# Scale columns made in the projection, their rows laid out in the pooling stage, first projection weights loaded during modulation

**Profiler page.** One profiled execution on the slowest core, in us unless ns is written; L12 is line 12 of the kernel. 1 busy time (PEld: TensorE's weight loads), 2 busy tenths in 40 slices (PEclk: granted clock), 3 DMA queues, 4 the chain that ended last, 5 costly groups with the idle time before them and its releaser, 6 DMA issues. The chain is left out here.

```text
span 6158.7 us, 86806 instructions
## 1 busy us (share of the span) xinstructions
PE 5368.3 (87%) x26015; PEld 4319.4 (70%) x26016; DVE 3376.4 (55%) x5696; ACT 2249.6 (37%) x3785; POOL 637.5 (10%) x680
## 2 busy tenths in 40 slices
PE   8899999678888869895999998999999889999980
PEld 4789988456666657684777876777777767877770
DVE  3452000267767754364565568565556685565565
ACT  5111111167767720132332345243334453333232
POOL 0000000012212000032000001010000010000005
PEclk9999999789999989897999999999999999999995
DMA  6212121256446233453464469474546795545458
GB/s 222 71 70 76 67 75 70 86 174 219 132 132 216 106 123 118 151 142 119 141 211 142 158 215 329 135 242 148 190 135 231 235 337 172 173 153 193 140 177 276
DMA packets 702730, 1001.54 MB, mean 163 GB/s; under 512 B 36544, under 2 KB 541485, under 8 KB 692563
## 3 DMA queue, kind: packets, MB, share of 16 engines
q1 hardware_dynamic: 639732, 750.95, 36.6%
q0 software_dynamic: 62816, 248.31, 12.7%
HBM read 763.14 MB, written 235.98 MB: 162 GB/s over the span
## 5 line engine op out<-in xcount | busy, mean ns | idle before, releaser
L1989 DVE TENSOR_TENSOR x_wl<-x_raw,x_wh 128x2048 fp32r<-128x2048 f32 x444 | 1009.1, 2288 | 300.6 <-ACT x_wh L1912 300.2
L2159 PE MATMUL x_psb<-x_wh,x_xh 128*128 128x512 f32 x2592 | 1044.2, 403 | 35.2 <-issue 22.9
L1912 ACT CAST x_wh<-x_raw 128x2048 fp32r<-128x2048 f32 x444 | 842.5, 1911 | 587.8 <-PE x_psb L2162 381.9
L2162 PE MATMUL x_psb<-x_wh,x_xl 128*128 128x512 f32 x2592 | 1022.6, 395 | 0.0
L2161 PE MATMUL x_psb<-x_wl,x_xh 128*128 128x512 f32 x2268 | 895.3, 395 | 0.0
L2159 PEld LDWEIGHTS x_psb<-x_wh,x_xh 128*128 128x128 f32 x2592 | 494.0, 191 | 146.7 <-issue 21.1
L2162 PEld LDWEIGHTS x_psb<-x_wh,x_xl 128*128 128x128 f32 x2592 | 493.4, 190 | 107.4
L2159 PE MATMUL x_psb<-x_wh,x_ah 128*128 128x512 f32 x1296 | 539.6, 416 | 20.7 <-DVE x_al L2015 16.8
L2162 PE MATMUL x_psb<-x_wh,x_al 128*128 128x512 f32 x1296 | 522.0, 403 | 0.0
L2161 PEld LDWEIGHTS x_psb<-x_wl,x_xh 128*128 128x128 f32 x2268 | 433.7, 191 | 85.5
L980 DVE TENSOR_REDUCE t_mx<-t_pss 128x1 f32<-128x512 f32 (+3 forms) x640 | 381.1, 609 | 197.1 <-PE t_pss L1036 108.8
(11 more groups left out here) (332 smaller groups left out, 8982.4 us busy)
## 6 DMA issues: line engine op xcount, KB each, us to landing
x_raw<-in_w_gate_up SPq DMA_DIRECT2D x592, 512.0 KB, 5.2
x_raw<-in_w_down SPq DMA_DIRECT2D x296, 512.0 KB, 5.0
y_d<-t_blank SPq DMA_DIRECT2D x8, 12288.0 KB, 47.8
y_d<-x_y SPq DMA_DIRECT2D x162, 256.0 KB, 2.4
x_brow<-in_b_gate_up POOLq DMA_DIRECT2D x37, 1024.0 KB, 5.9
zt_d<-j_z SPq DMA_DIRECT2D x144, 256.0 KB, 2.1
wm<-in_w_mod SPq DMA_DIRECT2D x24, 1024.0 KB, 5.7
j_raw<-in_w_in POOLq DMA_DIRECT2D x22, 1024.0 KB, 6.4
```

Source lines behind the costliest of these rows:

```text
L1912: nc.scalar.copy(wh[i % RAW][:, :, :], raw[:, i % RAW]).then_inc(whi, 1)
L1989: nc.vector.tensor_tensor(wl[i % RAW][:, :, :], raw[:, i % RAW], wh[i % RAW][:, :, :].bitcast(F32), ALU.subtract).then_inc(wlo, 1)
L2159: nc.tensor.matmul(out, still, wk, start=(k == 0), stop=False)
L2162: ins = nc.tensor.matmul(out, low[:, k, t], wk, start=False, stop=False)
```

**Timings so far.**

| what | value |
|---|---|
| median of three runs | 6143.18 us (6142.52 to 6146.22) |
| the profiled execution's own time; its span | 6160.27 us; 6158.7 us |
| TensorE busy, share of the span | 5368.3 us, 87% |
| VectorE, ScalarE, GpSimd busy | 55%, 37%, 10% |
| the 32 matmuls of L306 and the four copies of L357 | 156.39 to 167.38 us |
| first matmul of the projection (L609) | at 180.91 us |
| granted clock 155 to 170, 170 to 181, 181 to 190, 190 to 200 us | 0.73, 0.50, 0.72, 1.00 |
| granted clock in all of 200 to 1153 us | 1.00 |
| TensorE busy 181 to 1100 us | all of it |
| first matmul of the pooling stage (L733) | at 1170.45 us |
| `w_wh` high part in the pooling stage (ScalarE, L688) | 1158.18 us, for 0.62 us |

**Task.**

```python
mod = (c_act @ w_mod[l] + b_mod[l])[:, None, :]
shift_m, scale_m, gate_m, shift_f, scale_f, gate_f = jnp.split(mod, N_MOD, axis=-1)
u = rms_norm(x, g_pre_mix[l]) * (1.0 + scale_m) + shift_m
z = u @ w_in[l]                       # 2048 x 1024 @ 1024 x 5632
q, k, v, p, ga, gp = jnp.split(z, splits, axis=-1)
...
y_pool = multiscale_pool(p, w_pool_group[l], pool_scale[l]) @ w_pool_branch[l]
...
x = x + gate_m * rms_norm(mix_out, g_post_mix[l])
u = rms_norm(x, g_pre_ffn[l]) * (1.0 + scale_f) + shift_f
f = routed_experts(u, w_router[l], ...)      # top 4 of 32 experts
x = x + gate_f * rms_norm(f, g_post_ffn[l])
```

**Change tried.** The making of `gcol`, of the second `shift` and of the second `gain` goes from the end of `modulate` to VectorE's part of `project`, behind its first split. The 32 matmuls, the four copies and the store to `outgain_d` go to `pool_mix`, with PSUM and SBUF of their own; there the matmuls stand ahead of TensorE's other work and the copies behind ScalarE's L688. The buffer `j_raw` is allocated around both stages. In `modulate` four small buffers (`brow`, `bcol`, `lamv`, `lprod`) lie inside it, and GpSimd issues its first load once the store of `bcol` has landed.

```diff
--- before.py
+++ after.py
@@ -153,20 +153,18 @@
         u = sb("m_u", [P, 2, KD, P])
         junk = sb("m_junk", [P, D], BF16)
         vrow = sb("vrow", [P, P])
-        bcol = sb("bcol", [P, BANK])
-        brow = sb("brow", [P, 4, P])
-        lamv = sb("lamv", [1, 4, HD])
-        lprod = sb("lprod", [1, 2, HD])
+        brow = g.jraw[:, 0:2].rearrange("p k (a c) -> p (k a) c", c=P)
+        bcol = g.jraw[:, 2:4].rearrange("p k n -> p (k n)")
+        lamv = g.jraw[0:1, 4, :].rearrange("p (n c) -> p n c", c=HD)
+        lprod = g.jraw[0:1, 5, 0:2 * HD].rearrange("p (n c) -> p n c", c=HD)
         lsum = sb("lsum", [1, 4])
         ones1 = sb("ones1", [1, P])
         csil = sb("csil", [P, KD])
-        mod = sb("mod", [P, 6 * KD])
+        mod = g.mod
         modrow = sb("modrow", [1, 2, W])
-        gcol = sb("gcol", [P, 4, KD])
         rms = sb("m_rms", [P, NT])
         posi = sb("posi", [P, NT], I32)
         posf = sb("posf", [P, NT])
-        outgain = wm[0:1, 0:2].rearrange("p a k n -> p (a k n)").rearrange("p (n d) -> p n d", n=4)
         HT = NT // 2
         rot = u[:, :, :, :].rearrange("p a k c -> p (a k) c").rearrange("p (t v) c -> p t v c", v=2)
         trigs = x[:, XR - 1].rearrange("p (n t c) -> p n t c", t=NT, c=HALF)
@@ -182,10 +180,9 @@
         sig, csil_ready = sem("m_sig"), sem("m_csil")
         dlink, plink = sem("m_dlink"), sem("m_plink")
         lam_sum, lam_exp, lam_one, lam_ps = sem("m_ls"), sem("m_le"), sem("m_lone"), sem("m_lps")
-        bps, bread, gains_ready, gain_ps, trig, sines = (sem("m_bps"), sem("m_bread"), sem("m_gr"), sem("m_gps"),
-                                                         sem("m_trig"), sem("m_sines"))
+        bps, bread, trig, sines = sem("m_bps"), sem("m_bread"), sem("m_trig"), sem("m_sines")
         bias_done, row_out, cols_done, cols_read = sem("m_bd"), sem("m_rowout"), sem("m_cols"), sem("m_cread")
-        gain_out, kept = sem("m_go"), sem("m_kept")
+        kept = sem("m_kept")
         rot_set, rot_ready, rot_ps, rot_copied = sem("m_rset"), sem("m_rr"), sem("m_rps"), sem("m_rc")
         squared, mean, rooted, scaled = sem("m_sq"), sem("m_mean"), sem("m_root"), sem("m_scaled")
         turned, u_ready, lo_done, adjusted = sem("m_turned"), sem("m_uready"), sem("m_lo"), sem("m_adj")
@@ -217,10 +214,8 @@
                     sp.wait_ge(wused, j - RING + 1)
                 sp.dma_start(wm[:, j % RING], w_mod[:, :, j * W:(j + 1) * W]).then_inc(wloaded[j % RING], 16)
             sp.wait_ge(bias_done, 1)
-            sp.dma_start(g.bcol_d, bcol[:, :]).then_inc(kept, 16)
-            sp.wait_ge(gain_out, 4)
-            sp.dma_start(g.outgain_d, outgain.rearrange("p n d -> p (n d)")).then_inc(kept, 16)
-            sp.wait_ge(kept, 32)
+            sp.dma_start(g.bcol_d, bcol).then_inc(kept, 16)
+            sp.wait_ge(kept, 16)
 
         @block.gpsimd
         def _(pool):
@@ -238,6 +233,9 @@
                 if t >= XR:
                     pool.wait_ge(turned, t - XR + 1)
                 nc.gpsimd.dma_start(x[:, t % XR], xd[t]).then_inc(xin[t % XR], 16)
+            pool.wait_ge(kept, 16)
+            nc.gpsimd.dma_start(g.jraw[:, :, :], a.w_in[0].rearrange("(k p) n -> p k n", p=P)[:, :, 0:COLS]
+                                ).then_inc(g.jloaded, 16)
 
         @block.tensor
         def _(pe):
@@ -295,16 +293,6 @@
                 if 0 <= j - TU < NT:
                     turn(j - TU)
             columns(NCH - 1)
-            pe.wait_ge(gains_ready, 1)
-            pe.wait_ge(u_ready, NT)
-            for n in range(4):
-
-                if n >= 2:
-                    pe.wait_ge(gain_out, n - 1)
-                for k in range(KD):
-                    out = psw[0:1, k // 4, (k % 4) * P:(k % 4 + 1) * P] if n % 2 == 0 else pst[0:1, 0, k, :]
-                    last = nc.tensor.matmul(out, gcol[:, n, k:k + 1], g.ident[:, :], start=True, stop=True)
-                last.then_inc(gain_ps, 1)
 
         @block.scalar
         def _(act):
@@ -351,10 +339,6 @@
                     root(j - SQ - 1)
                 if 0 <= j - EV < NT:
                     shape(j - EV)
-            for n in range(4):
-                act.wait_ge(gain_ps, n + 1)
-                rows = (psw[0:1, :, :].rearrange("p b c -> p (b c)"), pst[0:1, 0].rearrange("p k c -> p (k c)"))[n % 2]
-                nc.scalar.copy(outgain[0:1, n], rows).then_inc(gain_out, 1)
 
         @block.vector
         def _(dve):
@@ -456,15 +440,6 @@
 
             dve.wait_ge(cols_done, NCH)
             link(nc.vector.tensor_tensor(mod[:, 2 * KD:], psm[:, 2 * KD:6 * KD], g.vcol[:, R_BMOD + 2 * KD:R_BMOD + 6 * KD], ALU.add))
-            m = 3 * KD
-            link(nc.vector.tensor_tensor(gcol[:, 0, :], mod[:, 2 * KD:3 * KD], g.vcol[:, R_GPOST:R_GPOST + KD], ALU.mult))
-            link(nc.vector.tensor_copy(g.shift[:, 1, :], mod[:, m:m + KD]))
-            link(nc.vector.scalar_tensor_tensor(out=g.gain[:, 1, :], in0=mod[:, m + KD:m + 2 * KD], scalar=1.0,
-                                                in1=g.vcol[:, R_GFPRE:R_GFPRE + KD], op0=ALU.add, op1=ALU.mult))
-            link(nc.vector.tensor_tensor(gcol[:, 1, :], mod[:, m + 2 * KD:m + 3 * KD],
-                                         g.vcol[:, R_GFPOST:R_GFPOST + KD], ALU.mult))
-            link(nc.vector.tensor_copy(gcol[:, 2, :], g.gain[:, 1, :]))
-            nc.vector.tensor_copy(gcol[:, 3, :], g.shift[:, 1, :]).then_inc(gains_ready, 1)
 
 
 COLS = 2 * P
@@ -490,13 +465,13 @@
     with ExitStack() as ctx:
         sb, ps, sem = allocators(nc, ctx)
         RING = 4
-        raw = sb("j_raw", [P, KD, COLS])
+        raw = g.jraw
         wh = [sb(f"j_wh{i}", [P, KD, COLS], F32R) for i in range(2)]
         wl = [sb(f"j_wl{i}", [P, KD, COLS], F32R) for i in range(2)]
         z = sb("j_z", [P, RING, BANK])
         swap = sb("j_swap", [P, 2, BANK])
         psz = ps("j_psz", [P, RING, BANK])
-        wloaded, hi_done, lo_done = sem("j_w"), sem("j_hi"), sem("j_lo")
+        wloaded, hi_done, lo_done, glink = g.jloaded, sem("j_hi"), sem("j_lo"), sem("j_glink")
         made, copied, roped, dlink = sem("j_made"), sem("j_copied"), sem("j_roped"), sem("j_dlink")
         stored = [sem(f"j_st{i}") for i in range(RING)]
         block = ctx.enter_context(nc.Block())
@@ -518,7 +493,6 @@
 
         @block.gpsimd
         def _(pool):
-            nc.gpsimd.dma_start(raw[:, :, :], w[:, :, 0:COLS]).then_inc(wloaded, 16)
             with pool.Fori(1, BLOCKS) as b:
                 pool.wait_ge(lo_done, b)
                 nc.gpsimd.dma_start(raw[:, :, :], w[:, :, ds(b * COLS, COLS)]).then_inc(wloaded, 16)
@@ -563,6 +537,17 @@
                                         ALU.subtract).then_inc(lo_done, 1)
 
             split_lo(1, 0)
+
+            link = Link(dve, glink)
+            mod, m = g.mod, 3 * KD
+            link(nc.vector.tensor_tensor(g.gcol[:, 0, :], mod[:, 2 * KD:3 * KD], g.vcol[:, R_GPOST:R_GPOST + KD], ALU.mult))
+            link(nc.vector.tensor_copy(g.shift[:, 1, :], mod[:, m:m + KD]))
+            link(nc.vector.scalar_tensor_tensor(out=g.gain[:, 1, :], in0=mod[:, m + KD:m + 2 * KD], scalar=1.0,
+                                                in1=g.vcol[:, R_GFPRE:R_GFPRE + KD], op0=ALU.add, op1=ALU.mult))
+            link(nc.vector.tensor_tensor(g.gcol[:, 1, :], mod[:, m + 2 * KD:m + 3 * KD],
+                                         g.vcol[:, R_GFPOST:R_GFPOST + KD], ALU.mult))
+            link(nc.vector.tensor_copy(g.gcol[:, 2, :], g.gain[:, 1, :]))
+            link(nc.vector.tensor_copy(g.gcol[:, 3, :], g.shift[:, 1, :]))
 
             def body(kind, b, slot, unit, last):
                 for n, (m, t) in enumerate(units_of(kind)):
@@ -650,10 +635,13 @@
         wh = sb("w_wh", [P, PG, P], F32R)
         wl = sb("w_wl", [P, PG, P], F32R)
         y = sb("w_y", [P, 2, T])
+        outgain = sb("w_outgain", [1, 4, D])
         psy = ps("w_ps", [P, 4, BANK])
+        psg = ps("w_psg", [1, 2, D])
         ploaded, wloaded = [sem("w_pl0"), sem("w_pl1")], sem("w_wl")
         cleared, wsplit, dlink, mixed = sem("w_clr"), sem("w_ws"), sem("w_dl"), sem("w_mix")
         hi_done, lo_done, made, left = sem("w_hi"), sem("w_lo"), sem("w_made"), sem("w_left")
+        gain_ps, gain_out, kept = sem("w_gps"), sem("w_gout"), sem("w_kept")
         wlow, stored, table = sem("w_wlow"), [sem("w_st0"), sem("w_st1")], sem("w_tab")
         block = ctx.enter_context(nc.Block())
         p_row = 2 * QKW + VW
@@ -668,10 +656,13 @@
                 if q >= 1:
                     sp.wait_ge(left, 4 * q)
                     sp.dma_start(g.yt_d[(q - 1) * P:q * P, :], y[:, (q - 1) % 2, :]).then_inc(stored[(q - 1) % 2], 16)
+            sp.wait_ge(gain_out, 4)
+            sp.dma_start(g.outgain_d, outgain[:, :, :].rearrange("p n d -> p (n d)")).then_inc(kept, 16)
             sp.wait_ge(left, 4 * PG)
             sp.dma_start(g.yt_d[(PG - 1) * P:PG * P, :], y[:, (PG - 1) % 2, :]).then_inc(stored[(PG - 1) % 2], 16)
```

(15 more changed lines are left out.)

**After the run.** Run time stayed within half a per cent, down by 0.3%.

| | kernel before | changed kernel |
|---|---|---|
| median of ten runs | 6143.38 us (6137.82 to 6152.15) | 6125.99 us (6117.69 to 6132.69) |
| profiled execution's span | 6158.7 us | 6121.5 us |
| TensorE busy | 5368.3 us | 5347.6 us |

The ratio is 0.997, with a 95% interval of 0.9962 to 0.9978: the change takes 17.4 us off, somewhere between 14 and 23. The two spans differ by 37.2 us, over twice as much, so the two traces can't simply be subtracted.

What follows compares the result with a forecast made beforehand. It took a chain of single steps between modulation and projection, not TensorE or DMA bandwidth, as the bound where the change acts. 6143.2 - 18.5 + 0.5 = 6125.2 us; predicted 6125, range 6117 to 6134.

Steps and rivals of the forecast that it cites:

- What bounds it: a chain of single steps, not TensorE or DMA bandwidth: Between modulation and projection: single steps across the barrier, from `mod` at 155.11 us to the first projection matmul at 180.91.
- The early load is done well before `mod`: In modulation: after the small `bcol` store, the 1 MB load, 5.9 us from issue to cast, ends well before 155 us.
- The first matmul comes 18.5 us earlier: At the projection's start: barrier, table load, cast and low part remain, putting the first matmul near 162.4 us, 18.5 earlier.
- The gain passes through the projection whole: In the projection: TensorE fills it from the first matmul, so all 18.5 us should pass through; 1.2 GHz start expected again.
- The pooling stage costs 0.5 us because ScalarE, busy with four copies, may be late for the first high part: In the pooling stage: ScalarE, in order behind four copies, may start up to 1.5 us late; counted as 0.5 us.
- The way to no gain: Load late behind `bcol`, pooling layout delaying the high part by 11 us, experts clock falling a little more: about 6145 us.

**Why the prediction was right.**

The main cause of the 17.4 us (6143.38 to 6125.99) is the shorter chain between the end of modulation and the first matmul of the projection: 25.80 us in the trace before, 6.87 in the trace after, 18.93 less. With the early weight load undone alone the chain took 11.83 us and the kernel 6132.95; with the layout of the rows put back alone it took 20.74 us and the kernel 6137.62; with both undone and only the new buffer placement kept it took 25.03 us and the kernel 6146.45, which is the time of the kernel before (6149.28 on that chip, ratio 0.9996, 0.9987 to 1.0005). The whole change gave 6125.64 there. Against the kernel with the new placement alone, moving the layout took 13.5 us off the time (13.20 off the chain) and loading early 8.8 (4.29 off the chain).

- **What bounds it: a chain of single steps, not TensorE or DMA bandwidth.** Right. In the kernel before, TensorE stood idle for 14.57 us until the first low part of the weights was there, and the transfers were idle for most of the stretch from 141 to 171 us.
- **The early load is done well before `mod`.** Right: it was issued at 137.15 us, behind the store of `bcol`, which shares its buffer, and the last byte moved by 142.5, over 9 us ahead of `mod` at 151.88. After the barrier ScalarE goes from its table load straight to the rounding, with no wait for the weights.
- **The first matmul comes 18.5 us earlier.** Right, 18.93 from the end of `mod`. The parts are 12.27 us of layout, 1.60 us of waiting for the late 16 KB store, and 5.06 us of weight load. The prediction allowed 0.4 us for gaps between the steps and 1.3 for the barrier; the trace has 0.19 and 1.21. Its terms add up to 162.3 us where it wrote 162.4, so the remaining chain was put 0.4 us too long, 7.3 us for 6.87.
- **The gain passes through the projection whole.** Right: it took 974.19 us before and 973.69 after, and 973.3 to 974.5 in the other four traces, with TensorE filled. It starts at 1.2 GHz in both kernels, as said: the granted clock was 0.50 from 158.7 to 162.8 us after the change and from 180.9 to 186.1 us before, and TensorE had been idle for over 10 us ahead of its first matmul in both.
- **The pooling stage costs 0.5 us because ScalarE, busy with four copies, may be late for the first high part.** The step that missed. ScalarE was not late; it waited another 1.82 us for VectorE after the last copy. The term was 1.15 us in place of 0.5 in these two traces (first pooling matmul 16.50 us into the stage against 15.35) and 0.8 on average over six. It came in ahead of ScalarE's work: the stage's weights were ready 0.8 to 1.1 us later in all three traces with the layout there than in the three without. Why stays open: 32 small matmuls and an instruction transfer of 0.02 MB stood beside the loads in just these three, and the two were not told apart. The error is too small to show in the time.
- **The way to no gain (a late load, a full 11 us in the pooling stage, a lower clock for the experts).** None of the three happened. TensorE spent 184 us of the experts stage at 1.2 GHz before and 150 after. That is no effect of the change either: over six traces the stage took 3133.8 to 3155.9 us with 131 to 184 us at 1.2 GHz, and both ends of the range belong to the old order of work. So the 14.4 us by which it shrank between the first two traces are not owed to the edit.

The sum by the traces is 18.93 less 1.15, which is 17.8 us; measured are 17.4 (interval 14 to 23) in one session and 23.6 (13 to 28) in the other. That the forecast of 6125.2 us lies 0.8 from the measured 6125.99 is therefore luck beyond what the steps can promise: the gain of the chain was put 0.4 us too small and the cost in the pooling stage up to 0.65 too small, two errors that cancel in part, and the measurement is no sharper than 5 us. One thing stays open: the early load alone gained 11.7 us, or 8.8 against the kernel with the same buffers, and the chain explains only 4.3 to 5.1 of it. The intervals of the single kernels are some 6 us either way, so this may be noise. A candidate stands in the traces ahead of the chain: `mod` was ready at 151.2 to 151.9 us in the three traces with the early load and at 153.8 to 156.0 in the three without, a lead that was there before the load was issued and whose cause no run shows.

**What to carry to other kernels.**

At a border between stages, follow the critical chain step by step and ask of each step who needs its result: here 12.3 us of small matmuls and copies, and the landing of a store, stood between two stages though the result was read over 2,000 us later. A first load that needs only a free buffer belongs in the stage ahead, even if the buffer must be shared with things that die early there. Two profiles of a 6 ms kernel can differ by more than a 17 us effect in stages that the change doesn't touch, so measure the gain as an interval between two events beside the change, and let several timed runs confirm it.

**What the runs showed of the hardware.**

- The weights loaded at the head of the pooling stage came into use 0.8 to 1.1 us later when 32 small matmuls stood at the head of TensorE's work there (3.97 to 4.09 us against 3.04 to 3.18 to the rounding of the weights), though those matmuls touch neither the loaded buffers nor the queue. A 0.02 MB instruction transfer appeared among the loads in the same three kernels. The Trainium skill, "Runtime: NRT & Kernel Launch", section "Instruction fetch mechanics", says that each sequencer fetches its program in blocks of 16 KiB through a DMA queue of its own; one packet of 0.02 MB agrees with that in size, but no run here shows that it caused the delay.
- Without any edit to it, the experts stage varied by 22 us (0.7%) over six traces, and TensorE's time at 1.2 GHz in it by 53 us along with it: 131 us in the shortest trace, 184 in the longest. TensorE's busy time was 2894.95 and 2920.85 us. The granted clock of the stage to two digits, 0.97 in every trace, hides this.
- The projection keeps TensorE filled and starts at 1.2 GHz, for 3.2 to 5.7 us. Its length over six traces, 973.27 to 974.49 us, is 971.6 or 971.7 plus half of that time: a microsecond at the lower level cost half a microsecond.
- The table load of ScalarE took 1.28 us at the start of the projection in every trace, and after the change it is on the chain: the 1 MB of weights had landed by 142.5 us, and the table load began at 153.09.
